# First expert's rows taken from rows kept on chip by one-hot products, a ring of eight weight units, roots at the end in groups

### Which function is being tuned?

```python
x = x + (mix @ p['w_out']).astype(x.dtype)
x = x + memory_attend(rmsnorm(x, p['norm_mem_g']), mk, mv, p['w_mem_q'], p['w_mem_o'])
x = x + hier_moe(rmsnorm(x, p['norm_ffn_g']), ...)
# hier_moe: t is (576, 1024); gate is (576, 16) with two entries in a row that are not zero
for e in range(N_EXPERTS):
    y = (jax.nn.silu(t @ w_g[e]) * (t @ w_u[e])) @ w_d[e]
    out = out + gate[:, e:e + 1] * y.astype(jnp.float32)
# then the final rmsnorm
```

### What does the change do?

The first expert's rows are no longer gathered: VectorE builds a one-hot matrix `slot0` (row by place), and TensorE multiplies the normalized rows by it, which gives them transposed. For that `moe_input` writes the normalized rows over `X` itself, in place of `h3`; it comes after the transposes of the rows and waits until the row tile's store to `acc_rows` has landed. The ring of raw weight units grows from six to eight; the two new ones lie where `X` was, and the final rows are loaded into the ring's place (`fin`). VectorE's bookkeeping between the router and the first expert moves in part behind the first splits, the product for the gates behind the first expert's gate products. The roots of the final norm are taken in three groups in place of six single ones. The loops of SyncE and VectorE over the experts are written out.

```diff
-RING = 6
-SLOT_OF = (0, 1, 4, 5, 2, 3)
+RING = 8
...
-        moe_raw = at("moe_raw", R_RING, [P, RING, UNIT])
...
+        moe_raw = [at(f"moe_raw{i}", off, [P, UNIT]) for i, off in enumerate(
+            [R_RING + 4 * UNIT * k for k in (0, 1, 4, 5, 2, 3)] + [R_X, R_X + 4 * UNIT])]
+        fin = at("fin", R_RING, [P, 4, D])
...
+        slot0 = at("slot0", R_H + 12288, [P, TILES, P])
...
+        END_COLS = [(0, 2), (2, TILES), (TILES, TILES + 1)]
...
             def step_load(e, j, last=False):
 
                 name, who, part = step_unit(j, last)
+                n = 6 * e + j + 2
 
                 def free():
-                    if fixed(e, 1) and j < 4:
-                        sp.wait_ge(pj_full, PJ[("mem_q", 4) if j < 2 else ("w_mem_o", 1, 4)][0] + 1)
+                    if n < 6:
+                        sp.wait_ge(pj_full, PJ[("mem_q", 4) if n < 4 else ("w_mem_o", 1, 4)][0] + 1)
+                    elif n < RING:
+                        sp.wait_ge(h3_out[0], 16 * 3)
+                        sp.wait_ge(h3_out[1], 16 * 2)
+                        sp.wait_ge(xt_done, 2)
                     else:
-                        sp.wait_ge(lo_done, 6 * e + (j - 3))
-
-                load((2 + j) % RING, free, name, e + who, part)
+                        sp.wait_ge(lo_done, n - (RING - 1))
+
+                load(n % RING, free, name, e + who, part)
 
             def acc_store(t):
                 pj_read(sp, ("w_mem_o", 1, t))
-                sp.dma_start(acc_rows[P * t:P * t + ROWS[t], :], x_tile(t)).then_inc(acc_out, 16)
+                sp.dma_start(acc_rows[P * t:P * t + ROWS[t], :], x_tile(t)).then_inc(acc_out[t], 16)
 
             for n in range(2):
                 load(n, lambda: sp.wait_ge(pj_full, PJ[("mem_q", 4)][0] + 1), "w_exp_gate", 0, n)
-            for e in range(2):
-                for j in range(6):
+            for e in range(E):
+                for j in range(4 if e == E - 1 else 6):
                     if e == 0 and j == 2:
                         for t in range(3):
                             acc_store(t)
...
-                    step_load(e, j)
-            with sp.Fori(1, E // 2 - 1) as i:
-                for b in range(2):
-                    for j in range(6):
-                        step_load(2 * i + b, j)
-            for j in range(6):
-                step_load(E - 2, j)
-            for j in range(4):
-                step_load(E - 1, j, last=True)
+                    step_load(e, j, e == E - 1)
 
             def out_rows(t):
                 return O[0][0, P * t:P * t + P, :] if t < 4 else O[1][0]
 
             def acc_load(t, landed):
-                sp.dma_start(x_tile(t), acc_rows[P * t:P * t + ROWS[t], :]).then_inc(landed, 16)
...
             pool.wait_ge(chosen_ready, 1)
             pool.memset(xg[:, :, :], 0.0).then_inc(xg_clear, 1)
-            pool.memset(xs[:, :], 0.0).then_inc(xg_clear, 1)
-            pool.wait_ge(xg_clear, 2)
+            pool.wait_ge(xg_clear, 1)
...
-            gather(0, idx_sb[:, 0:1])
             gather(1, idx_sb[:, 1:2])
-            pool.wait_ge(acc_out, 16 * TILES)
+            for t in range(TILES):
+                pool.wait_ge(acc_out[t], 16)
...
-            for t in range(TILES + 1):
-                root(("end", t))
+            for c in END_COLS:
+                root(("end", c))
...
             def moe_input(t):
                 r = ROWS[t]
-                if t >= 2:
-                    dve.wait_ge(h3_out[t % 2], 16 * (t // 2))
+                dve.wait_ge(acc_out[t], 16)
+                dve.wait_ge(tr_full, TR[("x2", t, 1)][0] + 1)
                 dve.wait_ge(rs_ready, RS[("x2", t)] + 1)
-                dve.scalar_tensor_tensor(out=h3[0:r, t % 2, :], in0=x_tile(t), scalar=rs[0:r, 3, t:t + 1],
+                dve.scalar_tensor_tensor(out=x_tile(t), in0=x_tile(t), scalar=rs[0:r, 3, t:t + 1],
                                          in1=gffn[0:r, :], op0=ALU.mult, op1=ALU.mult).then_inc(h3_ready, 1)
 
...
-                if t >= 2:
-                    moe_input(t - 2)
                 if t:
                     for c in range(2):
                         add_rows("w_mem_o", c, t - 1, X, xw)
                 if t >= 2:
                     x2_T(t - 2)
+                    moe_input(t - 2)
                 if t >= 3:
...
+            link(dve.scalar_tensor_tensor(out=key0, in0=pos[:, :, 0], scalar=1.0, in1=chosen[:, :, 0], op0=ALU.add, op1=ALU.mult))
+            link(dve.tensor_scalar(key0, key0, -1.0, None, ALU.add))
+            for t in range(TILES):
+                dve.tensor_scalar(slot0[:, t, :], lane[:, :], key0[:, t:t + 1], None, ALU.is_equal).then_inc(slot0_ready, 1)
...
+            def x_first(g):
+                for k in range(4):
+                    for t in range(TILES):
+                        r = ROWS[t]
+                        if g == 0 and k == 0:
+                            pe.wait_ge(slot0_ready, t + 1)
+                        ins = mm(px[g][:, P * k:P * k + P], X[0:r, t, P * (4 * g + k):P * (4 * g + k) + P], slot0[0:r, t, :],
+                                 t == 0, t == TILES - 1)
+                ins.then_inc(xt_done, 1)
+
+            x_first(0)
...
+            x_first(1)
...
+            split_lo(0, 0, 0)
+            split_lo(0, 0, 1)
+            dve.wait_ge(pj_full, PJ[("gates",)][0] + 1)
+            parts = pj[PJ[("gates",)][3]][:, 0:3 * E].rearrange("p (c e) -> p c e", c=3)
+            link(dve.tensor_copy(gsl[:, :], parts[:, 0]))
+            link(tt(gsl[:, :], gsl[:, :], parts[:, 1], ALU.add))
+            tt(gsl[:, :], gsl[:, :], parts[:, 2], ALU.add).then_inc(pj_dve, 1)
+
+            split_lo(0, 0, 2)
+            dve.wait_ge(pj_dve, PJ[("entries",)][2] + 1)
...
+            for e in range(E):
+                step(e, e % 2, last=e == E - 1)
...
-            x_turn(0, 0, 16)
-            pe.wait_ge(xl_done, 2)
-            pj_read(pe, ("gates",))
+            pj_read(pe, ("entries",))
             for part in range(2):
+                pe.wait_ge(xl_done, part + 1)
                 gate_or_up(pg[0], 0, part, part, part + 1)
+
...
```

More of the change, by code:

```diff
@@ L98, in projection_plan @@
     plan += [(("router", t), "V") for t in range(2, TILES)]
-    plan += [(("pos",), "V"), (("entries",), "V"), (("gates",), "V")]
+    plan += [(("pos",), "V"), (("entries",), "V"), (("gates",), "V", 1)]
     return plan
@@ L329, in layer_program @@
         pmT = at("pmT", R_F + 8192, [P, 2, 2 * MH, P])
-        h3 = at("h3", R_F + 16384, [P, 2, D])
+        moe_raw = [at(f"moe_raw{i}", off, [P, UNIT]) for i, off in enumerate(
+            [R_RING + 4 * UNIT * k for k in (0, 1, 4, 5, 2, 3)] + [R_X, R_X + 4 * UNIT])]
+        fin = at("fin", R_RING, [P, 4, D])
         wh = [at(f"wh{i}", off, [P, UNIT], F32R) for i, off in enumerate(
@@ L369, in layer_program @@
         idx_f = scratch[:, 2822:2824]
+        key0 = scratch[:, 2800:2805]
         listed = scratch[:, 2760:2760 + E]
@@ L399, in layer_program @@
         kp_in, vp_in, cmk_in, cmv_in = sem("kp_in"), sem("vp_in"), sem("cmk_in"), sem("cmv_in")
-        gffn_in, gfin_in, acc_out = sem("gffn_in"), sem("gfin_in"), sem("acc_out")
+        gffn_in, gfin_in, slot0_ready = sem("gffn_in"), sem("gfin_in"), sem("slot0_ready")
+        acc_out = [sem(f"acc_out{t}") for t in range(TILES)]
         stored = sem("stored")
@@ L439, in layer_program @@
             + [k for t in range(TILES) for k in ([("x1", t - 2)] if t >= 2 else []) + [("diff", t)]]
-            + [("x1", t) for t in range(TILES - 2, TILES)] + [("x2", t) for t in range(TILES)] + [("end", t) for t in range(TILES + 1)]
-            + [("again", t) for t in range(TILES)])}
+            + [("x1", t) for t in range(TILES - 2, TILES)] + [("x2", t) for t in range(TILES)] + [("end", c) for c in END_COLS] + [("again", c) for c in END_COLS[:2]])}
         STAT = {"mem": 0, "x": 1, "x1": 2, "x2": 3, "end": 4, "again": 15}
@@ L460, in stat_of @@
             name, t = key
+            if name in ("end", "again") and not isinstance(t, int):
+                return slice(0, P), STAT[name], slice(*t)
             if name in ("gla", "diff"):
@@ L483, in x_tile, with fin_tile @@
             return X[0:ROWS[t], t, :]
+        def fin_tile(t):
+            return fin[:, t, :] if t < 4 else x_tile(4)
         def xw_tile(t):
@@ L584, in load @@
                     src = src.rearrange("a p n -> (a p) n")
-                sp.dma_start(moe_raw[:, SLOT_OF[n_slot], :], src).then_inc(moe_in[n_slot], 16)
+                sp.dma_start(moe_raw[n_slot][:, :], src).then_inc(moe_in[n_slot], 16)
             def step_load(e, j, last=False):
                 name, who, part = step_unit(j, last)
+                n = 6 * e + j + 2
                 def free():
-                    if fixed(e, 1) and j < 4:
-                        sp.wait_ge(pj_full, PJ[("mem_q", 4) if j < 2 else ("w_mem_o", 1, 4)][0] + 1)
-                    else:
-                        sp.wait_ge(lo_done, 6 * e + (j - 3))
```

(151 more changed lines are left out.)

### What did one profiled run look like?

How to read it: one execution, slowest core, us unless ns; L and a number is a source line. 1 busy time by engine, 2 the same in 40 slices (tenths; PEclk the granted TensorE clock), 3 DMA queues, 4 the chain that set the end, 5 groups by cost and what they waited for, 6 DMA issues and landing times.

```text
span 833.0 us, 9650 instructions
## 1 busy us (share of the span) xinstructions
PE 723.3 (87%) x3454; PEld 574.6 (69%) x3454; DVE 520.3 (62%) x668; ACT 418.3 (50%) x585; POOL 157.8 (19%) x174
## 2 busy tenths in 40 slices
PE   4989989999489899878898873999999999999980
PEld 3778777676366566557687762888888888877760
DVE  4533543563834554545645569798998988888853
ACT  5535543141433332324532241788778788777751
POOL 4102830011710010010000013012211112221024
PEclk9998989999788899898999875999999999999995
DMA  9412331402625000013004464899999999999954
GB/s 336 127 52 102 135 125 54 158 3 111 227 91 237 1 1 1 0 51 127 0 1 184 154 232 141 318 355 384 371 376 373 384 376 380 378 359 372 351 157 142
DMA packets 32002, 160.97 MB, mean 193 GB/s; under 512 B 5900, under 2 KB 6234, under 8 KB 17116
## 3 DMA queue, kind: packets, MB, share of 16 engines
q1 hardware_dynamic: 22960, 140.56, 44.5%
q0 software_dynamic: 5056, 10.01, 4.7%
q10 hardware_dynamic: 3948, 9.90, 3.2%
HBM read 149.06 MB, written 19.50 MB: 202 GB/s over the span
## 4 chain that ended last, share of the span: by engine, by line
PE 57%; DVE 14%; DMA 13%; ACT 7%; issue 6%; SPq 1%; POOL 1%; ACTq 0%; DVEq 0%; POOLq 0%
PE pj L1977 40%; PE scores L1977 10%; DMA moe_raw<-in_w_exp_gate 9%; ACT wh L865 3%; PE tr_a L1985 3%; DVE wl L1339 2%; PE tr_v L1977 2%; DMA moe_raw<-in_w_exp_down 2%; PE tr_v L1985 2%; DVE w_lo L1367 1%; DMA raw<-in_dense 1%; DMA X<-acc_rows 1%; DVE w_lo L1339 1%; DMA acc_rows<-y,idx_sb 1%; PE tr_a L2362 1%
## 5 line engine op out<-in xcount | busy, mean ns | idle before, releaser
L1339 DVE TENSOR_TENSOR wl<-moe_raw,wh 128x2048 fp32r<-128x2048 f32 x96 | 218.4, 2289 | 38.3 <-ACT wh L865 37.6
L865 ACT ACTIVATE wh<-moe_raw 128x2048 fp32r<-128x2048 f32 x96 | 182.2, 1921 | 42.1 <-PE pj L1977 13.3
L721 POOL TENSOR_SCALAR rs<-stat 128x1 f32<-128x1 f32 (+4 forms) x32 | 13.5, 422 | 377.8 <-ACT sq_scr L878 201.8
L1977 PE MATMUL pj<-w_hi,xT_hi 128*128 128x512 f32 (+2 forms) x192 | 73.9, 385 | 10.6 <-DVE w_lo L1367 10.6
L1977 PE MATMUL pj<-w_lo,xT_hi 128*128 128x512 f32 (+2 forms) x192 | 71.9, 374 | 0.0
L1977 PE MATMUL pj<-w_hi,xT_lo 128*128 128x512 f32 (+2 forms) x192 | 71.8, 374 | 0.0
L1367 DVE SCALAR_TENSOR_TENSOR w_lo<-raw,pack_a,w_hi 128x512 fp32r<-128x512 f32 (+2 forms) x64 | 44.7, 759 | 39.7 <-ACT w_hi L910 39.6
L783 POOL DMA_INDIRECT acc_rows<-y,idx_sb x15 | 23.8, 1588 | 227.5 <-ACT y L1271 213.5
L1977 PE MATMUL pj<-wh,xgh 128*128 128x512 f32 x128 | 52.4, 410 | 3.7 <-DVE xgl L1339 3.7
L925 ACT ACTIVATE pdT<-tr_a 128x256 f32<-128x256 f32 (+4 forms) x24 | 9.4, 391 | 88.1 <-PE tr_a L1985 88.1
L1977 PE MATMUL scores<-wh,hTh 128*128 128x512 f32 x128 | 50.6, 395 | 1.4 <-DVE hTl L1339 1.4
(11 more groups left out here) (386 smaller groups left out, 1583.6 us busy)
## 6 DMA issues: line engine op xcount, KB each, us to landing
moe_raw<-in_w_exp_gate SPq DMA_DIRECT2D x32, 1024.0 KB, 10.8
moe_raw<-in_w_exp_up SPq DMA_DIRECT2D x32, 1024.0 KB, 9.8
moe_raw<-in_w_exp_down SPq DMA_DIRECT2D x32, 1024.0 KB, 11.1
raw<-in_dense SPq DMA_DIRECT2D x17, 1024.0 KB, 6.9
xT_raw<-in_xT SPq DMA_DIRECT2D x4, 512.0 KB, 11.5
x_rows<-in_x_prompt SPq DMA_DIRECT2D x4, 512.0 KB, 12.2
xw<-in_x_prompt ACTq DMA_DIRECT2D x1, 2048.0 KB, 8.5
h_rows<-h ACTq DMA_DIRECT2D x4, 512.0 KB, 4.2
```

Source lines behind the costliest of these rows:

```text
L721: link(pool.tensor_scalar(rs[rows, n, cs], stat[rows, n, cs], EPS, None, ALU.add))
L865: act.activation(wh[s4][:, :], moe_raw[:, SLOT_OF[s6], :], ACT.Copy).then_inc(hi_done, 1)
L1339: return dve.tensor_tensor(out, a, b, op)
L1977: return pe.matmul(out, lhsT, rhs, start=start, stop=stop, skip_group_check=True)
```

### How long did it take before?

| what | value |
|---|---|
| median of 3 runs | 832.38 us (822.7 to 834.6) |
| the profiled execution's own time | 834.87 us |
| its span | 833.0 us |
| PE busy | 723.3 us (87%) |
| DVE busy | 520.3 us (62%) |
| ACT busy | 418.3 us (50%) |
| POOL busy | 157.8 us (19%) |
| mean granted TensorE clock | 0.915 |

### Faster or slower?

The kernel now needs 4.2% more time.

The changed kernel takes 864.5 us in the median of 10 runs against 831.8 us before: 1.0425 times as long, 95% interval 1.0371 to 1.0479. The profiled execution took 858.5 us, its span is 856.8 us.

What follows compares the result with a forecast made beforehand. VectorE and TensorE alternately wait up to the first expert product; then weights, splits and products run at nearly one pace. Added 17 + 2 + 6 + 3, removed 6 + 5 + 1: +16, so 848 us, 836 to 857 in 8 of 10 cases.

Steps and rivals of the forecast that it cites:

- VectorE now waits for row tiles to reach DRAM: Before the normalizations of tiles 0 and 3: waiting for their stores adds about 17 and 6 us, plus 2 at lower clock.
- the one-hot products are a gain of 6 us: Choice of experts to first gate product: matrix and 40 warm products, 13 to 14 us, replace the gather; gain about 6.
- The bookkeeping put behind expert 0's first splits: In expert 0: VectorE's bookkeeping falls there and gives back about 3 us.
- The ring of eight: In the experts' weight stream: two more raw units in flight spare some 5 us of late weight waits.
- The roots in groups: In the final norm: grouped roots spare about 1 us.

### Why was the prediction wrong?

The prediction was 848 us with 836 to 857; the time is 864.5 us. The direction was right, the size about half.

**The main cause is that VectorE now waits for row tiles to reach DRAM: 26.8 of the 32.9 us.** The change writes the normalized rows over `X`, so each tile's normalization must wait until its store has landed. The prediction read this: a store behind four weight units lands after 13 us, VectorE stands before it from about 446 us, some 17 us of wait for tile 0, 6 for tile 3 and 2 for products at the lower clock. The profile after has 17.7 and 7.3 us of wait, and the choice of experts comes 26.8 us late (17.7 and 9.2 by stretches) where the sum had 25. With the stores issued ahead of the weights, nothing else changed, the kernel took 840.7 us and the stretch to the choice of experts was as long as before (50.8 against 50.6 us). So it was the place in the queue: a store ahead of the weights lands in 2.6 us. The Trainium skill (DMA: Bandwidth & Descriptors, Queues, rings and completion order) says that on each DMA engine descriptors are consumed in ring order; the trace agrees, with 13.1 us behind four units against 2.6 us ahead of them.

**The step that failed: that the one-hot products are a gain of 6 us.** The prediction set the 17.4 us from the choice of experts to the first gate product, and 2 us for a start at the lower clock, against 13 to 14 us for the one-hot matrix and 40 products, which were to keep TensorE warm and run under VectorE's sums. That stretch took 22.0 us, 4.5 us more than with the gather. The start at the higher clock did give back about 2.1 us in expert 0 (20.4 us to its hidden rows' transposes, against 22.5 us with the gather put back), so a gain of 6 was a loss of about 2.4.

Above all, the products did not keep TensorE warm. The granted clock had fallen before them, from 1.00 to 0.70 in 500 to 502 us, while TensorE was still busy with the router's products of 20 columns; it was 0.50, the 1.2 GHz level, in the wait for the choice and stayed there through some 15 us of one-hot products without a gap, so that the halves took 10.98 and 7.94 us. When the stores stood first and TensorE ran 22 unread products of 512 columns in its waits, the granted clock was 1.00, the halves took 6.1 us each, and the first gate product came 15.1 us after the choice in place of 22.0. So some 7 us are the clock's. (The time was 835.5 against 840.7 us without these products; the intervals of the two overlap.) The price was also somewhat too low: 15.1 us at a granted clock of 1.00 against 13 to 14, an estimate for which the prediction named no row.

Nor was the gather as dear as it was taken to be. When the stores stood first and the gather was put back in place of the products, with the bookkeeping left where the change puts it, the first gate product followed 14.1 us after the choice, and the time was 834.3 us. VectorE's sums did not cover the products either: the list of entries stands behind the first half in TensorE's order, and VectorE waited 6.6 us for it. The Trainium skill (TensorE: Matmul & The Clock Gate, What's actually happening) says that the throttled state is the default and that activity releases it; here products that the profile shows as busy without a gap for 10.98 us left the clock at 0.50, and the measurement decides.

**The bookkeeping put behind expert 0's first splits: right in kind, too small.** The prediction had 3 us given back in expert 0. That stretch is only 3.5 us longer in the changed kernel, but its gate products run at the higher clock there. With the gather put back, so that they start at the lower clock as in the kernel before, it is 22.5 against 16.9 us: 5.6 us. The chain of waits goes through that bookkeeping up to 552.8 us and then through the splits behind it.

**The ring of eight: right in sign, half in size.** Its late weight waits are gone from ScalarE's waits, and from expert 0 to expert 14 it is 251.5 in place of 254.2 us: 2.7 us where the prediction had 5. The steps are 18.0 us long in both kernels while weights are on time, and the 251.5 us are 14 of them, so there was no more to win.

**The roots in groups: no gain.** The prediction had 1 us won; the stretch from expert 14's hidden rows to the end is 0.8 us longer, and with the stores issued first (three kernels) it took 45.9 to 46.9 us, against 45.4 before the change. In the trace the multiplications of tiles 2, 3 and 4 now stand in a row behind one root, where before only the last tile's was left. Ring and roots were not tried alone, so their causes are read from the traces and not shown.

The terms that were off sum up: 8.4 us for the products (2.4 instead of -6), 2.6 for the bookkeeping, 2.3 for the ring, 1.8 for the roots and 1.8 for the waits, about 17, which is the distance from +16 to +32.9. That the waits came out within 2 us was no luck: mechanism and size were read from rows.

### What carries over to other kernels?

When a buffer is overwritten in place, ask where the transfer that reads it stands in its queue: a store that nobody waited for may lie behind megabytes of loads, and issuing it first can be all that is needed (here 864.5 to 840.7 us). Before a gather is replaced by products, take the price of a product of just that form and type, at the clock that TensorE has when it comes to it; and ask what else fills the time of the gather, since here 3.3 of the 17.4 us were bookkeeping that could be moved. Grouping small operations saves instructions, but by the trace of the end here it holds back what could have flowed one by one.

### What was not expected of the hardware?

Twenty float32 products of 128 columns (16 over 128 rows, 4 over 64), shown as 40 records, took 10.98 us at a granted clock of 0.50 and 6.1 us at 1.00. The clock also fell with TensorE busy: over 500 to 502 us the profile after shows it as busy without a gap, with products of 20 columns for the most part, and the granted clock was 0.70, after 1.00 in the 2 us before and ahead of 0.50. With TensorE busy for all of 519.1 to 534.0 us, the granted clock stayed at 0.50, while in the kernel before the products of 512 columns that began at 516.5 us ran at 0.50 up to 521 us and at 1.00 after that.
